# A scan that begins on 20 of 26 projected tiles, with the other six projected in pieces between its levels

## The chip, the cores and the metric

One core of a Trainium2 chip runs the whole program. The metric is the device time of one execution in microseconds; smaller is better.

## The reference, cut to what matters

One layer of a streaming encoder on 512 frames of 1024 channels, all in float32. Its computation:

```python
h = rms_norm(x, norm_mix_g)
p = h @ w_in                                  # 1024 -> 3328 columns: 26 tiles of 128
y_conv = short_conv_mixer(p[..., :1536])      # u, gate, c: 12 tiles
y_rwkv = rwkv7_mixer(p[..., 1536:])           # r, k, v: 12 tiles; two tiles of low rank inputs (wa, g)
x = x + concat(y_conv, y_rwkv) @ w_out
x = x + moe_ffn(rms_norm(x, norm_ffn_g))      # router, top 4 of 32 experts
return rms_norm(x, norm_final_g)

# short_conv_mixer: y = gate * conv3(c * u), then RMS over each group of 64 channels, times a gain
# rwkv7_mixer, per head of 64 channels and per frame t:
sa = state @ (-kk_t)
state = state * w_t + outer(sa, kk_t * a_t) + outer(v_t, k_t)
o_t = state @ r_t
# o is normed per head, gets gn_w, gn_b and a bonus term, and is multiplied by a gate g
```

The mixer reads earlier frames only. The recurrence is computed exactly, in another form (below).

## The kernel before

Five engines run instruction streams of their own, written out by hand in one function (`build`), and meet at semaphores. `fills` plans which bank of PSUM (eight banks) each product goes to; `fill(name)` makes TensorE wait until the bank's previous content was evacuated, and `filled(engine, name)` makes a reader wait until it is full. No scheduler is at work: the order on an engine is the order of the code.

**Projections.** The frames are normed and transposed (`hT`). Weights arrive two tiles at a time in four buffers; a tile is eight matmuls of 128x512 (line 1451, sixteen instructions, as a float32 matmul is two), evacuated by ScalarE (`evacuate_p`, line 611). All 26 tiles are projected ahead of the scan: r, k, v, wa, g, then u, gate and c of the convolution. Between tiles stand small products: from the low rank inputs (line 1437), and sums over heads (line 1398). VectorE makes the scan's inputs out of the tiles: token shift, decay, a long reciprocal (line 908), and at last four products with exponentials, after which it raises `cm_ready`.

**The scan.** The 512 frames are eight chunks of 64, handled in four pairs (`cp` 0 to 3, called blocks here). Each chunk needs the inverse of a triangular 64x64 matrix per head, which is built in five levels. One level is: X products (`level_x`, line 1493), ScalarE copies them (line 695), U products (`level_u`, line 1504), VectorE adds them (line 845) and transposes the sum (line 986). GpSimd multiplies a mask onto a matrix for every level (line 508). TensorE fills the time between with products that other parts need (`products`, line 1474), the state update of the previous pair (`chunk_in`, `chunk_state`), its output and the norm of the output two pairs back. All these are of 64x64 float32, 16 matmuls or 32 instructions a group. `products` alternates over all four quarters of the array; `level_x` and `level_u` finish one chunk, on two quarters, then the other.

**The convolution.** GpSimd computes it between the masks of the first two to three blocks, in 16 pieces of two instructions (`conv_piece`, lines 455 to 472). Its sums of squares are packed on TensorE (line 1407, in block 2), spread again with four products (lines 1627 and 1648, in block 3), and GpSimd multiplies the inverse in (`conv_norm`, lines 491 and 493) after its last mask.

**The tail.** After the last block TensorE runs the last two chunks' state and output, interleaved with the output projection (`project`, line 1668): four row tiles of 128 frames by two column halves, eight matmuls each. VectorE adds x, norms, and transposed rows go to the router (lines 1709 and 1716). Meanwhile GpSimd splits the expert biases into bfloat16 parts (lines 518 to 525), as soon as the scan's output is complete and the biases have arrived.

**The experts.** Routing tables are built, GpSimd gathers rows, and 32 experts follow, each with 12 MB of weights streamed in (gate-up products on line 1782, down products on line 1832).

Two lines matter for the start of the scan. GpSimd sets the first state to zero once the weight ring's first buffer is done with, and TensorE's first product waits for that as well as for VectorE's inputs:

```python
pool.memset(state[0], 0.0)
pool.drain().then_inc(init_done, 1)
...
pe.wait_ge(cm_ready, 1)
pe.wait_ge(init_done, 2)
```

## Time and profile before

| what | value |
|---|---|
| median of three runs | 1542.72 us (1538.22 to 1548.15) |
| the profiled execution: its time, its span | 1542.35 us, 1540.4 us |
| TensorE busy | 1390.7 us, 90% of the span |
| VectorE, ScalarE, GpSimd busy | 488.6, 192.7, 271.3 us |
| first projection matmul | 21.03 us |
| first product of the scan | 220.47 us |
| first level product of the blocks 0 to 3 | 223.98, 249.96, 283.32, about 319.25 us |
| first product of the tail | 351.79 us |
| last product of router logits | about 446.0 us |
| first expert weight matmul | 473.45 us |

Times inside the execution are counted from the span's start. PEld is TensorE's weight load, which overlaps its matmuls. A matmul's record reaches up to about 0.2 us over the start of the next one, so paces are read from consecutive starts, as the chain of waits gives them.

### The profile page before, as it was taken

The numbers are of one execution on the slowest core, as the hardware profiler recorded it, in microseconds if no ns is written. First come the engines' busy times: TensorE is split into PE (matmuls) and PEld (weight loads), VectorE is DVE, ScalarE is ACT, GpSimd is POOL, SyncE is SP. The second block draws the span as 40 slices with busy tenths as digits, with TensorE's granted clock in tenths as the row PEclk, the third lists the DMA queues.
The fourth block names the chain that finished last, engine by engine and source line by source line (L and its number), as shares of the span: only waits on it lengthen the run. The fifth ranks groups of instructions, "written<-read, shape, count | busy, mean of one in ns | idle before, by whom it ended". The sixth has DMA issues, their size and how long they took to land.

```text
span 1540.4 us, 26576 instructions
## 1 busy us (share of the span) xinstructions
PE 1390.7 (90%) x10000; PEld 549.8 (36%) x10001; DVE 488.6 (32%) x1124; ACT 192.7 (13%) x346; POOL 271.3 (18%) x205
## 2 busy tenths in 40 slices
PE   6999987889756989999999999899989899999993
PEld 3444447775432323332322333232323222322320
DVE  1124546563444223222223222222322222322311
ACT  3003312331110000000010000000000000100012
POOL 0000028531501112111111121121112111111210
PEclk9999999999987999999999999999999999999996
DMA  8221010002567999999999999999999999999913
GB/s 333 77 82 55 28 55 5 4 3 47 207 251 314 366 414 415 408 415 414 415 411 373 393 407 414 413 408 413 416 414 415 411 414 413 415 407 395 391 55 125
DMA packets 75021, 454.79 MB, mean 295 GB/s; under 512 B 12670, under 2 KB 12670, under 8 KB 24048
## 3 DMA queue, kind: packets, MB, share of 16 engines
q1 hardware_dynamic: 63184, 432.90, 68.8%
q0 software_dynamic: 10624, 16.80, 4.6%
q10 hardware_dynamic: 1152, 4.19, 0.7%
q8 instruction: 48, 0.79, 0.2%
q14 instruction: 13, 0.11, 0.0%
HBM read 443.75 MB, written 16.84 MB: 299 GB/s over the span
## 4 chain that ended last, share of the span: by engine, by line
PE 60%; issue 17%; DMA 15%; DVE 3%; POOLq 1%; DVEq 1%; ACT 1%; POOL 1%; ACTq 0%; SPq 0%
PE psum L1782 21%; PE psum L1832 12%; DMA weight_ring<-in_w_gu 12%; PE psum L1789 7%; PE psum L1840 4%; PE psum L1668 3%; DMA work_area<-h_scratch,rows_to_gather 3%; DVE work_area L845 1%; PE psum L1767 1%; PE psum L1493 1%; PE psum L1806 1%; PE psum L1474 1%; PE psum L1504 1%; PE psum L1769 1%; PE psum L1796 1%
## 5 line engine op out<-in xcount | busy, mean ns | idle before, releaser
L1782 PE MATMUL psum<-weight_ring,work_area 128*64 128x512 f32 x2048 | 470.7, 606 | 29.5 <-DMA weight_ring<-in_w_gu 24.4
L1782 PEld LDWEIGHTS psum<-weight_ring,work_area 128*64 128x64 f32 x2048 | 139.6, 138 | 331.3 <-issue 281.5
L540 POOL DMA_INDIRECT sum_scratch<-work_area,rows_to_add x32 | 51.8, 1620 | 837.3 <-DVE tail_sums L853 449.0
L849 DVE TENSOR_SCALAR work_area<-psum 128x512 f32<-128x512 f32 (+1 forms) x48 | 31.6, 686 | 502.1 <-PE psum L1806 258.3
L1451 PE MATMUL psum<-work_area,weight_ring 128*128 128x512 f32 x416 | 183.1, 598 | 5.2 <-issue 2.7
L1789 PE MATMUL psum<-weight_ring,work_area 128*32 128x512 f32 x1024 | 123.1, 598 | 0.0
L1832 PE MATMUL psum<-weight_ring,work_area 128*64 128x512 f32 x512 | 122.9, 618 | 0.0
L1832 PE MATMUL psum<-work_area 128*64 128x512 f32 x512 | 122.1, 614 | 0.0
L1451 PEld LDWEIGHTS psum<-work_area,weight_ring 128*128 128x128 f32 x416 | 78.7, 192 | 108.8 <-issue 108.8
L771 ACT ACTIVATE work_area<-psum 128x512 f32<-128x512 f32 x32 | 19.1, 597 | 625.1 <-PE psum L1806 327.1
L536 POOL DMA_INDIRECT work_area<-h_scratch,rows_to_gather x62 | 64.1, 1033 | 37.5 <-DVEq L1212 18.9
L1832 PEld LDWEIGHTS psum<-weight_ring,work_area 128*64 128x64 f32 x512 | 34.3, 140 | 75.9 <-issue 75.2
L1832 PEld LDWEIGHTS psum<-work_area 128*64 128x64 f32 x512 | 34.2, 140 | 75.9 <-issue 75.4
L790 ACT ACTIVATE work_area<-psum,work_area 128x512 f32<-128x512 f32 x32 | 22.0, 687 | 305.2 <-PE psum L1840 200.9
L853 DVE SCALAR_TENSOR_TENSOR tail_sums<-psum,work_area 64x512 f32<-64x512 f32 x16 | 11.9, 743 | 151.5 <-ACT work_area L792 151.5
L1789 PEld LDWEIGHTS psum<-weight_ring,work_area 128*32 128x32 f32 x1024 | 26.7, 109 | 90.2 <-issue 90.2
L1668 PE MATMUL psum<-weight_ring,work_area 128*128 128x512 f32 x128 | 56.5, 596 | 0.0
L540 POOL DMA_INDIRECT sum_scratch<-tail_sums,rows_to_add x32 | 45.0, 1406 | 9.8 <-issue 9.8
L849 DVE TENSOR_SCALAR work_area<-iota_tables,work_area 128x256 bf16<-128x256 f32 x136 | 43.8, 382 | 0.0
L845 DVE TENSOR_TENSOR work_area<-psum,channel_params 128x512 f32<-128x512 f32 x74 | 38.8, 566 | 14.5 <-PE psum L1769 13.4
L1767 PE MATMUL psum<-tables,work_area 128*128 128x128 f32 x132 | 23.1, 303 | 20.3 <-DMA work_area<-h_scratch,rows_to_gather 20.3
L845 DVE TENSOR_TENSOR work_area<-work_area 128x512 f32<-128x512 f32 (+4 forms) x65 | 40.2, 639 | 3.9
(219 smaller groups left out, 1209.6 us busy)
## 6 DMA issues: line engine op xcount, KB each, us to landing
weight_ring<-in_w_gu SPq DMA_DIRECT2D x256, 1024.0 KB, 21.5
weight_ring<-in_w_down SPq DMA_DIRECT2D x64, 1024.0 KB, 20.6
work_area<-in_w_down SPq DMA_DIRECT2D x64, 1024.0 KB, 20.1
weight_ring<-in_w_in SPq DMA_DIRECT2D x13, 1024.0 KB, 5.0
work_area<-in_x SPq DMA_DIRECT2D x8, 512.0 KB, 5.0
weight_ring<-in_w_out SPq DMA_DIRECT2D x1, 4096.0 KB, 25.3
h_scratch<-work_area ACTq DMA_DIRECT2D x4, 512.0 KB, 7.4
sum_scratch<-work_area ACTq DMA_DIRECT2D x4, 512.0 KB, 9.3
```

Of the source, the lines that this page charges most:

```text
L536: pool.indirect_dma_start(xg, None, src, bass.IndirectOffsetOnAxis(ap=rows, axis=0), bounds_check=2 * T - 1, oob_is_err=False).then_inc(s_ ...
L540: pool.indirect_dma_start(dst, bass.IndirectOffsetOnAxis(ap=rows, axis=0), y, None, bounds_check=2 * T - 1, oob_is_err=False, compute_op=A ...
L790: last = nc.scalar.activation(y_a, bank(7), ACT.Copy, scale=gate_tab[:, 0, col])
L845: return nc.vector.tensor_tensor(out, a, b, op)
L849: return nc.vector.tensor_scalar(out, a, s1, None, op0)
L1451: last = mm(bank(b), wbuf[g % 4][:, k, m0:m0 + P], hT[:, k, :], start=(k == 0), stop=(k == KD - 1))
L1668: last = mm(bank(b), y_tiles[k][:, a * P:(a + 1) * P], wout_sb[:, k, n * 512:(n + 1) * 512], start=(k == 0), stop=(k == KD - 1))
L1767: nc.tensor.transpose(bank(5, k * P, (k + 1) * P), piece(xg_a, k, UP_ROWS), ident)
L1782: last = mm(half(f, c), xi_a[:, k, :], wgu_sb[:, k, c0:c0 + 512], start=(k == 0), stop=False, skip_group_check=True)
L1789: last = mm(quarter(q, 2), xi_b[:, k, :], wgu_sb[:, k, q * 512:(q + 1) * 512], start=(k == 0), stop=False, skip_group_check=True)
L1832: last = mm(half(f, 7), actT_a[:, k, :], wdn[h][:, k, f * 512:(f + 1) * 512], start=False, stop=(k == KD - 1), skip_group_check=True)
L1840: last = mm(quarter(q, 4), actT_b[:, k, :], wdn[h][:, k, f * 512:(f + 1) * 512], start=(k == 1), stop=(k0 == KD - 2), skip_group_check=True)
```

## The change

The projected tiles get a new order (`ORDER`): wa, g, k, r, v, then u, gate and c for each quarter of the convolution in turn. Only the first 20 (`NEARLY`) are projected ahead of the scan. The weights of the other six are loaded early into a place of their own (`late`), and TensorE projects them in 24 pieces of two matmuls (`late_piece`), at the ten places a block that `between(cp, slot)` marks, one in front of each half level: ten in block 0, ten in block 1, four in block 2. In block 3 four such places hold the first quarter row of the output projection instead (`project(0, 0, ...)`).

What goes with it:

- VectorE prepares the inputs in the order in which tiles come; the small products of line 1437 and 1398 move ahead.
- GpSimd runs the first eight convolution pieces ahead of the memset of the first state, after tiles 17 and 20, and the other eight in blocks 1 to 3 (`CONV_AT`). The norms of the first three quarters move into the scan (`NORM_AT`).
- The convolution's squares are summed and spread by one product with `head_ones` for each quarter (`CONV_SUMS`); VectorE inverts 128x512 values in halves (`conv_inverse`), where it inverted 128x512 values in quarters once for all.
- `level_x` and `level_u` take both chunks in turn and use all four quarters of the array; for that VectorE's transposition of the second chunk swaps the halves, in two instructions.
- The products QB come earlier; all groups of `products` now share PSUM banks 4 and 5, bank 6 holds single ones, bank 7 the late tiles. The copy of `tm_a` moves from VectorE to ScalarE.
- The bias `gn_b` is added to the bonus term once, ahead of the scan.
- In the tail the output projection stands in halves of four matmuls between the steps of the last chunks, and each transposed row tile follows sooner.
- The output weights are loaded when all tiles are projected; the second expert's down weights wait for the first gather.

```diff
+ORDER = (Q_WA, Q_G, *range(Q_K, Q_K + NJ), *range(Q_R, Q_R + NJ), *range(Q_V, Q_V + NJ),
+         *(q + j for j in range(NJ) for q in (Q_U, Q_B, Q_C)))
+NEARLY = 20
+N_CONV0 = 14
+NGP = NEARLY // GQ
+PIECES = 4
...
-        CONV_SUM_AT = 2
-        LORA_AT, NORM_AT = 8, 10
+        LORA_AT, KK_AT, BONUS_AT = 2, 4, 7
+        CONV_SUMS = {(0, 0): 0, (0, 2): 1, (2, 2): 2, (3, 2): 3}
...
-                    sp.dma_start(wout_sb, w_out.rearrange("(k p) n -> p k n", p=P)).then_inc(ld_wout, 16)
-
-            sp.wait_ge(w_used[0], 4)
+                    for n in range(NG - NGP):
+                        sp.dma_start(late[n], w_in[NGP + n]).then_inc(ld_late, 16)
+
+            sp.wait_ge(p_ready, NQ)
+            sp.dma_start(wout_sb, w_out.rearrange("(k p) n -> p k n", p=P)).then_inc(ld_wout, 16)
...
             sp.wait_ge(acc_set, 16 * NT)
+            sp.wait_ge(s_gath, 32)
             for k in range(KW):
                 down_chunk(1, k, 1)
...
-            pool.wait_ge(w_used[0], 4)
-            pool.memset(state[0], 0.0)
-            pool.drain().then_inc(init_done, 1)
...
-            pool.wait_ge(p_ready, NQ)
+            for j in range(2):
+                pool.wait_ge(p_ready, N_CONV0 + 3 * (j + 1))
+                for piece in range(4):
+                    conv_piece(4 * j + piece)
+            pool.wait_ge(w_used[0], (NGP + 3) // 4)
+            pool.memset(state[0], 0.0)
+            pool.drain().then_inc(init_done, 1)
             pool.wait_ge(cm_ready, 1)
+            CONV_AT = {7: (8,), 8: (9,), 9: (10,), 10: (11,), 13: (12,), 14: (13, 14), 15: (15,)}
+            NORM_AT = {3: 0, 5: 1, 16: 2}
...
-                    for n in range(step * 8 // 7, min((step + 1) * 8 // 7, 4 * NJ)):
+                    for n in CONV_AT.get(step, ()):
+                        if n % 4 == 0:
+                            pool.wait_ge(p_ready, N_CONV0 + 3 * (n // 4 + 1))
                         conv_piece(n)
-            for j in range(NJ):
-                conv_norm(j)
+                    if step in NORM_AT:
+                        conv_norm(NORM_AT[step])
+            conv_norm(NJ - 1)
...
+                for q in range(c + 1):
+                    rows = half_of(q) if c else slice(0, P)
+                    to = half_of(1 - q) if c else slice(0, P)
+                    last = nc.vector.transpose(TI[cp % 2][to, c, :, :].rearrange("p j t -> p (j t)"),
+                                               UI[cp % 2][rows, c, :, :].rearrange("p j t -> p (j t)"))
...
+            def conv_inverse(j, n):
+                if n == 0:
+                    dve.wait_ge(conv_root, j + 1)
+                z = pT[:, Q_C + j, n * 256:(n + 1) * 256]
+                last = nc.vector.reciprocal(z, z)
+                if n == 1:
+                    last.then_inc(conv_inv, 1)
+
+            CONV_INV = {(sc, sl + 1 + n): (j, n) for (sc, sl), j in CONV_SUMS.items() for n in range(2)}
...
+            def late_piece(n):
+                i, k0 = NEARLY + n // PIECES, n % PIECES * 2
+                b = fill(("p", i)) if k0 == 0 else fills["p", i][0]
+                m0 = i % GQ * P
+                for k in (k0, k0 + 1):
+                    last = mm(bank(b), late[i // GQ - NGP][:, k, m0:m0 + P], hT[:, k, :], start=(k == 0),
+                              stop=(k == KD - 1), skip_group_check=True)
+                if k0 == KD - 2:
                     last.then_inc(full[b], 1)
...
-                    b = fill((("X", lev), cp, c))
-                    for j in range(NJ):
+                b = [fill((("X", lev), cp, c)) for c in range(2)]
+                for j in range(NJ):
+                    for c in range(2):
                         for q in range(2):
-                            last = mm(cell_out(b, q, j), LB[(cp * NLEV + lev) % 2][half_of(q), c, j, :],
+                            last = mm(cell_out(b[c], q ^ c, j), LB[(cp * NLEV + lev) % 2][half_of(q), c, j, :],
                                       UI[cp % 2][half_of(q), c, j, :], start=True, stop=True)
...
+            MIX_ORDER = (4, 5, 6, 7, 0, 1, 2, 3)
+
+            def project(a, n, first_k, last_k):
+                if first_k == 0:
+                    b = fill(("x2", a, n))
+                else:
+                    b = fills["x2", a, n][0]
+                for step in range(first_k, last_k):
+                    k = MIX_ORDER[step]
+                    if a == 0 and n == 0 and k < NJ:
+                        pe.wait_ge(conv_done, k + 1)
...
+            def between(cp, slot):
+                if cp < 2 or (cp == 2 and slot < 4):
+                    late_piece(cp * 10 + slot)
+                if cp == last_cp and slot in (3, 5, 7, 9):
+                    if slot == 3:
+                        pe.wait_ge(ld_wout, 16)
+                        pe.wait_ge(y_ready, 1)
+                    project(0, 0, slot - 3, slot - 1)
...
             chunk_in(NCH - 2)
+            project(0, 1, 0, 4)
             o_bank = fill(("o", NCH - 2))
             out_of_keys(NCH - 2, o_bank, True)
             out_of_state(NCH - 2, o_bank, False)
+            chunk_state(NCH - 2)
             scan_squares_sum(last_cp - 1)
+            project(0, 1, 4, KD)
```

How instructions move, in three places. TensorE at the start of the scan; `chunk_masks,work_area` is a product that turns a tile frame-major, `psum<-weight_ring 64x64` a level product. Before:

```order
L1451 MATMUL psum<-work_area,weight_ring 128x512 x48
L1474 MATMUL psum<-work_area 64x64 x32
L1493 MATMUL psum<-weight_ring 64x64 x16
L1474 MATMUL psum<-chunk_masks,work_area 64x64 x16
L1504 MATMUL psum<-weight_ring 64x64 x16
L1474 MATMUL psum<-work_area 64x64 x16
L1493 MATMUL psum<-weight_ring 64x64 x16
L1504 MATMUL psum<-weight_ring 64x64 x16
L1515 MATMUL psum<-weight_ring 64x64 x16
```

And now (line 1490 is `late_piece`, 1668 a sum for the convolution, 1530 and 1543 the two halves of a level):

```order
L1480 MATMUL psum<-work_area,weight_ring 128x512 x48
L1510 MATMUL psum<-work_area 64x64 x32
L1530 MATMUL psum<-weight_ring 64x64 x16
L1510 MATMUL psum<-chunk_masks,work_area 64x64 x16
L1668 MATMUL psum<-work_area,tables 128x512
L1490 MATMUL psum<-work_area,weight_ring 128x512 x2
L1543 MATMUL psum<-weight_ring 64x64 x16
L1510 MATMUL psum<-work_area 64x64 x16
L1490 MATMUL psum<-work_area,weight_ring 128x512 x2
L1530 MATMUL psum<-weight_ring 64x64 x16
L1490 MATMUL psum<-work_area,weight_ring 128x512 x2
L1543 MATMUL psum<-weight_ring 64x64 x16
```

A piece of two matmuls of 128x512 now stands ahead of each half level. The row of 48 is the last six tiles ahead of the scan in both: tiles 21 to 26 before, 15 to 20 now.

GpSimd ahead of the scan and in its first levels. Before, from the memset of the state on:

```order
L449 MEMSET weight_ring 128x256
L508 ISA
L508 TENSOR_TENSOR weight_ring<-weight_ring,chunk_masks 128x512
L455 TENSOR_TENSOR work_area<-work_area 128x512
L457 TENSOR_SCALAR work_area<-work_area,channel_params 128x512
L508 TENSOR_TENSOR weight_ring<-weight_ring,chunk_masks 128x512
L463 TENSOR_SCALAR weight_ring<-work_area,channel_params 128x512
L465 TENSOR_TENSOR work_area<-work_area,weight_ring 128x511
L508 TENSOR_TENSOR weight_ring<-weight_ring,chunk_masks 128x512
```

And now, from the fifth convolution piece on (line 503 is the memset, 517 the mask, 492 and 494 the norm of the convolution's first quarter):

```order
L456 TENSOR_TENSOR work_area<-work_area 128x512
L458 TENSOR_SCALAR work_area<-work_area,channel_params 128x512
L464 TENSOR_SCALAR conv_lagged<-work_area,channel_params 128x512
L466 TENSOR_TENSOR work_area<-work_area,conv_lagged 128x511
L464 TENSOR_SCALAR conv_lagged<-work_area,channel_params 128x512
L466 TENSOR_TENSOR work_area<-work_area,conv_lagged 128x510
L471 TENSOR_TENSOR work_area<-work_area 128x512
L473 TENSOR_TENSOR work_area<-work_area 128x512
L503 MEMSET weight_ring 128x256
L517 TENSOR_TENSOR weight_ring<-weight_ring,chunk_masks 128x512 x4
L492 TENSOR_TENSOR work_area<-work_area 128x512
```

The memset has gone behind the pieces, and the first levels have masks only, until a norm stands among them.

TensorE from the first step of the tail on. Before (line 1668 is the output projection, 1548 to 1581 the last chunks, 1403 to 1427 norms and gate):

```order
L1548 MATMUL psum<-weight_ring 64x64 x8
L1581 MATMUL psum<-weight_ring 64x64 x8
L1571 MATMUL psum<-work_area,weight_ring 64x64 x8
L1407 MATMUL psum<-work_area,tables 128x128 x4
L1668 MATMUL psum<-weight_ring,work_area 128x512 x8
L1563 MATMUL psum<-weight_ring 64x64 x16
L1427 MATMUL psum<-work_area,lora_up 128x128 x4
L1581 MATMUL psum<-weight_ring 64x64 x8
L1668 MATMUL psum<-weight_ring,work_area 128x512 x8
```

And now (line 1649 is the output projection, 1588 to 1621 the last chunks, 1431 to 1455 norms and gate):

```order
L1588 MATMUL psum<-weight_ring 64x64 x8
L1649 MATMUL psum<-weight_ring,work_area 128x512 x4
L1621 MATMUL psum<-weight_ring 64x64 x8
L1611 MATMUL psum<-work_area,weight_ring 64x64 x8
L1603 MATMUL psum<-weight_ring 64x64 x16
L1435 MATMUL psum<-work_area,tables 128x128 x4
L1649 MATMUL psum<-weight_ring,work_area 128x512 x4
L1621 MATMUL psum<-weight_ring 64x64 x8
L1588 MATMUL psum<-weight_ring 64x64 x8
L1455 MATMUL psum<-work_area,lora_up 128x128 x4
```

A projection of eight matmuls has become two of four, with steps of the last chunks between.

## Rows read from the trace of the kernel before

**Rows 1.** The page, part 1: busy time, share of the span and instructions.

```profile
PE 1390.7 (90%) x10000; PEld 549.8 (36%) x10001; DVE 488.6 (32%) x1124; ACT 192.7 (13%) x346; POOL 271.3 (18%) x205
```

**Rows 2.** Windows by stage: length, busy time of each engine, granted clock, DMA.

```profile
223.98:249.96 25.98, 18.02 (x711) 17.02 (x713) 13.89 (x34) 7.07 (x19) 23.96 (x18) 1.00 0.12 46
249.96:283.32 33.36, 26.16 (x900) 23.55 (x897) 18.13 (x40) 9.03 (x23) 24.80 (x19) 0.90 0.02 4
283.32:319.25 35.93, 30.94 (x932) 27.17 (x934) 21.56 (x47) 11.99 (x27) 14.28 (x11) 0.95 0.02 4
319.25:351.79 32.54, 30.03 (x868) 25.50 (x867) 21.27 (x44) 11.75 (x27) 14.59 (x11) 1.00 0.01 3
351.79:446.00 94.21, 81.04 (x435) 46.13 (x434) 36.21 (x48) 10.90 (x21) 24.36 (x7) 0.96 0.39 144
```

**Rows 3.** Timeline, VectorE and TensorE, to 222 us: start, length, instruction, idle before.

```profile
176.17 12.95 DVE L908 RECIPROCAL weight_ring<-weight_ring 128x2048 f32<-128x2048 f32 x1
...
208.32 8.90 DVE L845 TENSOR_TENSOR work_area<-work_area,weight_ring 128x2048 f32<-128x2048 f32 x4 [12.01 <-ACT weight_ring L645]
...
205.82 13.97 PE L1451 MATMUL psum<-work_area,weight_ring 128*128 128x512 f32 x32 [0.26 <-issue]
...
220.47 1.16 PE L1474 MATMUL psum<-work_area 64*64 64x64 f32 x64 [0.67 <-POOLq L450]
```

**Rows 4.** Chain of waits in the first block: start, length, what.

```profile
224.06 1.30 POOLq L456
...
227.12 1.25 POOL weight_ring L508
...
239.59 1.24 POOLq L454
```

**Rows 5.** Chain of waits, prices of kinds of matmul.

```profile
253.69 0.47 PE psum L1474 x30
...
254.16 0.93 PE psum L1493 x32
...
304.95 3.67 PE psum L1407 x8
...
318.20 1.06 PE psum L1403 x2
...
331.38 1.91 PE psum L1627 x4
...
356.62 6.87 PE psum L1668 x16
```

**Rows 6.** Timeline, VectorE at the end of block 1.

```profile
272.25 0.98 DVE L845 TENSOR_TENSOR weight_ring<-weight_ring,psum 128x256 f32<-128x256 f32 x2 [2.33 <-PE psum L1504]
...
273.37 2.60 DVE L845 TENSOR_TENSOR weight_ring<-weight_ring,chunk_masks 128x256 f32<-128x256 f32 x2
...
276.06 0.77 DVE L986 STREAM_TRANSPOSE weight_ring<-weight_ring 128x256 f32<-128x256 f32 x2
```

**Rows 7.** Timeline, TensorE in the tail.

```profile
416.19 3.62 PE L1716 MATMUL psum<-work_area 128*32 128x128 f32 x16 [7.72 <-DVEq L1082]
...
419.74 14.14 PE L1668 MATMUL psum<-weight_ring,work_area 128*128 128x512 f32 x32
...
436.13 1.93 PE L1716 MATMUL psum<-work_area 128*32 128x128 f32 x16 [1.38 <-DVEq L1082]
```

**Rows 8.** Timeline, VectorE in the tail.

```profile
401.56 7.77 DVE L845 TENSOR_TENSOR work_area<-work_area,channel_params 128x512 f32<-128x512 f32 x2
```

**Rows 9.** Chain of waits ahead of the experts.

```profile
462.36 6.77 DMA work_area<-h_scratch,rows_to_gather
...
473.45 1.97 PE psum L1782 x3
```

**Rows 10.** Timeline of SyncE's DMA issues ahead of the experts.

```profile
457.47 2.04 SPq L389 DMA_DIRECT2D work_area<-in_w_down  x4
...
477.17 41.50 SPq L384 DMA_DIRECT2D weight_ring<-in_w_gu  x16
```

415 lines of the change are left out of this document (210 added, 205 removed).

## Prediction

> **What bounds the kernel now.** I read the page first: TensorE is busy for 90% of the span [rows 1]. Two thirds of that is the expert part; the change leaves its instructions alone, so it moves only with the moment at which it starts, 473.45 us, with its first weight matmul [rows 9]. Everything is decided ahead of that. The windows by stage [rows 2] split it: projections up to 220 us, four blocks of the scan (two chunks each, 26.0, 33.4, 35.9 and 32.5 us from first level to first level), and 94.2 us from the scan's last part to the last router logits. TensorE is busy without a gap in the projections, in the scan it is so for 105 of 127.8 us, and in the first block GpSimd is busy for 24.0 of 26.0 us. The chain of waits shows the last thing word by word: between two levels of the first block stand GpSimd's convolution instructions [rows 4].
>
> **Ahead of the scan.** Two tiles take 13.97 us and 0.26 us of gap [rows 3], 7.11 us a tile, so six fewer take 42.7 us from the 220.47 us at which the scan's first product ran: 177.8 us. Is the scan's input ready by then? In the new order the last value tile is number 14, so it leaves TensorE at about 131 us (36.8 us, six pairs of 14.23, and 9.1 us of side products). After it VectorE has one shift and two short groups of products, some 9 us, waits for ScalarE's last exponential (evacuated tile 15 is ahead of it: 144.7 us) and takes 8.90 us for the four long products [rows 3]: about 154 us. The long reciprocal (12.95 us [rows 3]) now lies over tiles 8 to 13. So 24 us of slack: the reordering itself costs nothing.
> What is late next is GpSimd. It now runs eight convolution pieces ahead of the memset on which TensorE's first product waits, and the second four need tile 20, evacuated 0.6 us after the last projection, at 178.4 us. Four pieces took 224.06 to 239.59 us with three masks of 1.25 us among them [rows 4]: 11.8 us. So the memset ends near 190.9 us and the first product runs at 191.1, not 177.8: **12 us of the 43 are lost to that wait**, and its end finds a TensorE that was idle. After 7.72 us idle its instructions took 3.62 us where the same took 1.93 us [rows 7]; I put 1.5 us for that. Gain up to the first level: 29.4 − 1.5 = **27.9 us** (26 with 2 us more of half clock, 41 if TensorE did not wait).
>
> **The scan.** First TensorE's own work, at the pace of consecutive starts. Level products take 0.93 us for 32 instructions, products that walk all four quarters of the array 0.47 us [rows 5]. Block 0 has ten groups of levels (9.3 us), nine of the second kind (4.2) and 2.3 us of key products; block 1 has 6.5 us of state, output and mean more, block 2 another 6.8 of statistics and convolution sums, block 3 nearly the same: 15.8, 22.3, 29.1 and 28.3 us, 95.5 together, of 127.8; the other 32.3 us are waits and half clock.
> The levels now walk all four quarters too: 40 × 0.46 = **−18.4 us** of work. They had two, so 0 would be the other end.
> Late projection pieces: 24, each two matmuls of 128x512 (four instructions). In bulk four cost 6.87 / 4 = 1.72 us; between small products the same shape cost 1.91 us [rows 5]. I take 1.91, as that row stands in the same place: **+45.8 us**. The Trainium skill's page "TensorEngine Tiling (Array Packing)", section Key Properties, says that a change of tiling mode drains the engine; it speaks against putting pieces there. By the bulk price the pieces would be 41.3 us, and the time 4.5 us less; the row agrees with the page.
> Four pieces of output projection enter block 3: +7.6 us. Convolution sums go from 3.67 and two of 1.91 us [rows 5] to four of about 1.06: −3.3 us. Sum of work: 95.5 − 18.4 + 45.8 + 7.6 − 3.3 = 127.2 us.
> Then the waits that stay. A half level now lasts at least about 1.7 us from its products to the next ones (0.7 for the products, 0.98 for two evacuations by VectorE [rows 6] or as much by ScalarE), since both chunks are waited for; with a piece in it TensorE has 2.9 us or more, so these waits are filled. Not filled are: (a) block ends: from the last level product 0.7, then VectorE's two adds 0.98, the diagonal added (2.60 us beside GpSimd, perhaps 0.9 alone), three transposes at 0.39 (the second chunk's is now two) and a copy of 0.8 [rows 6], 4.8 us with sequencing, against 3.3 us of work with a piece, 1.4 us without: 1.5, 2.5 and 4 us for blocks 0, 1 and 2. (b) the reciprocals of the convolution stand in VectorE's queue ahead of masks and copies that TensorE waits for; 256 columns cost 12.95 / 8 = 1.6 us: about 1.3 in block 0's second level, 1.6 at the ends of blocks 0 and 2. (c) a normalisation on GpSimd (two instructions as long as one piece, 2.9 us) ahead of block 0's last mask: 1.4 us. (d) in block 3 the last quarter of the first output projection waits for the last one: 1.7 us until the adds are done, 1.6 reciprocal, 3.3 normalisation with gaps, less 1.8 us of own work: 5 us idle, then 2 us at the end and 1.5 us of half clock. With 1.5 us of half clock elsewhere: about 22 us. Scan: 127.2 + 22 = 149, against 127.8: **+21 us**. The waits can be 8 (a and c hidden) to 30.
>
> **The tail.** Half products of the output projection now stand between the scan's last steps. Counting the order: 56 steps of 0.86 us (64 less the eight moved, 6.9 us), 12.7 us of other products, 2.9 us until the last chunk's reciprocal, 5.8 us for the first two row tiles' transposition and logits and 3.6 for waits in them, and 10.3 us for the last two. That makes 83.5 us from the sixth chunk to the last logits, where it was 94.2 [rows 2]: **−10.7 us**. Half comes from work moved into block 3. The rest is that the first transposed rows no longer wait 7.72 us [rows 7] behind VectorE's gate, whose two products took 7.8 us while GpSimd split the biases [rows 8]; in the new order 14 us of projection covers them. Between 3 and 15 us.
>
> **Start of the experts.** The second expert's down weights were issued at 457.47 us, ahead of the first gather [rows 10], and that gather needed 6.77 us from 462.36 [rows 9]. They now wait for the gather. Nothing in the trace shows the gather alone; it lies between nothing and 6.77 us, and I take half, since it shared its time with one other transfer: 3.3 us earlier. But 4 MB then start some 9 us later, and the second expert's weights, issued at 477.17 us [rows 10], queue behind them. Between the gather's landing at 469.1 and that issue nothing was under way, 8 us of room, so most of the delay fits: **−3 us**, between +3 and −7.
>
> **Sum.** −27.9 + 21 − 10.7 − 3 = −20.6 us, on the profiled execution's 1542.35 us (span 1540.4); the median of the runs is 1542.72, so the two stand alike. **Forecast 1522 us.** Small edits (the bias added once on VectorE, 1.7 us in slack; the chunk copies moved to ScalarE, which is busy for 12 of 36 us [rows 2]; the later load of the output weights, wanted some 25 us after its issue) I cost at nothing: if the last were late, block 3 would wait.
>
> **Rivals.**
> *The waits are swallowed.* TensorE's queue is filled, GpSimd has almost left the first block, so only some 10 us of waits stay in the scan: 1522 − 12, less 3 to 5 of the tail: 1506 us. For it: in block 1 11 us of waits lay open and pieces fit any of them. Against: the ends (a) are chains on VectorE that no piece shortens. 0.24.
> *The gain is eaten.* The waits in the scan make 30 us instead of 22, and the tail gives 5 instead of 11 because GpSimd's bias work, starting at the same distance from the last output, meets VectorE again: 1534 us, no change that can be told. For it: two products at 7.8 us [rows 8]. 0.16.
> *Half clock.* Mechanism: the 13 us of idling ahead of the scan drop the clock, and small products with pieces between them do not bring it back. Place: block 0 and on. Every us of TensorE work at half clock adds one. Up to 20 us of it the change still wins; beyond 36 us, all of block 0's work, it is slower than before by 1%: at two blocks' worth, 70 us, 1590. Against: after the wait at 416 us the next 32 instructions ran in 14.1 us, full speed [rows 7]; and the granted clock was 1.00 in block 0 [rows 2], though entered warm. For it: 0.90 and 0.95 in blocks 1 and 2 [rows 2]. The skill's page "TensorE: Matmul & The Clock Gate", part 1, has the throttled state as the default that activity releases, which leaves the case open. 0.06.
> *It does not do what it says:* late weights or output weights not there in time, or a bank of PSUM shared by too many (all products are on one pair now) so that each waits for an evacuation: 1540 to 1565 us. 0.06.
> Forecast with its own range 1514 to 1530: 0.48.
>
> **Numbers.** Range of eight in ten: 1503 to 1537. A measurement here can tell about 1%, 15.4 us, so faster means below 1527.3: most of the forecast's case (0.43) and the first rival, 0.67. Within 1%: the rest of the forecast, the second rival, a little of the others, 0.23. Slower 0.10.
>
> **What would show it.** In the profile after: first small product at 191 us with an idle of 12 to 13 us ahead of it and GpSimd as its releaser (if it is at 178, the time is 12 us better); pieces at 1.91 us per four; levels at half of their pace; blocks of 38, 39, 36 and 36 us; a wait of about 5 us in block 3 for the convolution's last normalisation; the first expert matmul 21 us earlier, with an expert part as long as before. The forecast is wrong if the blocks come out near 33 us, or if clock or expert part differ.

## The result: 0.8% slower, since the scan grew by 60 us and not by 21

The changed kernel takes 1555.72 us (median of 12 runs, 1551.83 to 1563.63), the kernel before 1544.60 us beside it: a ratio of 1.0084, 95% interval 1.0061 to 1.0107. The forecast was 1522 us, the range 1503 to 1537. It is a change within 1%, which had a chance of 0.23, but with the other sign than any case of the forecast but the two last rivals. The profiled execution took 1562.08 us (span 1560.4), 6 us above the median, and the one before 1542.35: 20 us apart, where the medians are 11 apart. Of the changed kernel's 12 executions six lie between 1551.8 and 1554.1 us and five between 1561.3 and 1563.6; the profiled one is of the longer ones, so some 9 us of the differences below belong to the two executions and not to the kernels.

The windows by stage of the changed kernel; columns as in [rows 2]:

```profile
192.41:239.05 46.64, 39.63 (x750) 23.41 (x754) 22.79 (x42) 11.57 (x26) 13.12 (x10) 0.87 0.01 2
239.05:283.82 44.77, 41.79 (x944) 26.93 (x940) 18.85 (x43) 11.47 (x28) 17.19 (x13) 0.92 0.01 3
283.82:335.44 51.62, 38.45 (x941) 29.34 (x940) 26.91 (x51) 11.96 (x29) 19.71 (x15) 0.83 0.32 125
335.44:380.09 44.65, 35.83 (x878) 26.07 (x877) 23.00 (x44) 10.71 (x26) 6.63 (x5) 0.84 0.01 3
380.09:470.65 90.56, 77.28 (x419) 43.74 (x418) 38.03 (x43) 11.01 (x21) 24.06 (x6) 0.93 0.41 152
```

The first number behind a stretch is its length, the next TensorE's busy time, and the third from the end the granted clock. Against [rows 2]: the first level product comes 31.6 us earlier (192.4 for 224.0), the four blocks take 187.7 us in place of 127.8, the tail 90.6 for 94.2. The logits end at 470.65, the first expert matmul is at 493.67:

| stage | predicted | measured |
|---|---|---|
| up to the first level product | −27.9 | −31.6 |
| scan, four blocks | +21 | +59.9 |
| tail | −10.7 | −3.6 |
| logits to first expert matmul | −3 | −4.4 |
| experts | 0 | −0.2 |
| sum | −20.6 | +20 |

The scan's term missed by 39 us, the tail's by 7, and the scan's alone turns the sign. The entry went as forecast. TensorE's timeline (start, length, instruction, idle before and its releaser):

```profile
188.20 1.99 PE L1510 MATMUL psum<-work_area 64*64 64x64 f32 x64 [13.01 <-POOLq L504]
192.41 1.14 PE L1530 MATMUL psum<-weight_ring 64*64 64x64 f32 x32 [2.23 <-POOL weight_ring L517]
```

The reader is to see the 13.01 us of waiting for GpSimd's memset (12 to 13 predicted), and that the 64 instructions then take 1.99 us, where before they took 1.16 [rows 3]: the granted clock from 187 to 192.41 us is 0.50, the lower level, 1.2 GHz.

Where do the 39 us more in the scan lie? At the end of block 0, three engines in one order of time:

```profile
229.64 0.98 DVE L857 TENSOR_TENSOR weight_ring<-weight_ring,psum 128x256 f32<-128x256 f32 x2 [5.04 <-PE psum L1543]
230.76 1.75 DVE L1038 RECIPROCAL work_area<-work_area 128x256 f32<-128x256 f32 x1
232.43 1.79 DVE L857 TENSOR_TENSOR weight_ring<-weight_ring,chunk_masks 128x256 f32<-128x256 f32 x2
234.32 1.37 DVE L1007 STREAM_TRANSPOSE weight_ring<-weight_ring 128x256 f32<-128x256 f32 x3
232.68 1.26 POOL L492 TENSOR_TENSOR work_area<-work_area 128x512 f32<-128x512 f32 x1 [4.80 <-DVE work_area L1038]
234.11 1.56 POOL L494 TENSOR_SCALAR work_area<-work_area,channel_params 128x512 f32<-128x512 f32 x1 [0.17 <-issue]
236.48 1.13 PE L1567 MATMUL psum<-weight_ring 64*64 64x64 f32 x32 [3.86 <-DVE weight_ring L999]
```

VectorE's reciprocal for the convolution's second quarter stands between the last level's adds and the next block's diagonal; as it ends, GpSimd begins the normalisation, and beside that the diagonal takes 1.79 us. TensorE waits 3.86 us and returns at half clock (0.50 granted from 236.4 to 239.0 us; 1.13 us for a group that takes 0.69 in block 3 of e10). In block 2 TensorE stands still twice in the middle of a group, where nothing is waited for:

```profile
308.21 0.29 PE L1603 MATMUL psum<-weight_ring 64*64 64x64 f32 x2
310.10 1.14 PE L1603 MATMUL psum<-weight_ring 64*64 64x64 f32 x30 [1.61 <-issue]
317.02 0.58 PE L1510 MATMUL psum<-work_area 64*64 64x64 f32 x10 [2.78 <-issue]
```

In block 3 the predicted wait for the last normalisation is there (4.64 us, 5 predicted), and in the tail one that was not predicted. TensorE, then VectorE:

```profile
370.44 2.07 PE L1649 MATMUL psum<-weight_ring,work_area 128*128 128x512 f32 x2 [4.64 <-POOLq L495]
422.05 1.32 PE L1448 MATMUL psum<-work_area,tables 128*128 128x128 f32 x8 [4.34 <-issue]
...
418.82 2.24 DVE L861 TENSOR_SCALAR work_area<-work_area,statistics 128x1024 f32<-128x1024 f32 x1
420.98 0.94 DVE L964 RECIPROCAL work_area<-work_area 128x128 f32<-128x128 f32 x1
```

The spread product (L1448) needs the reciprocal of 420.98, and that stands in VectorE's queue behind a row norm (2.24 us) and a residual, though ScalarE had its root at 413.79. The profile names no releaser; that it is this reciprocal follows from its end at 421.92, and e10 confirms it.

### The profile page after: what moved, and what is told of

Read it like the earlier page. It is cut to its first block, busy times and chain, and to the rows that moved or that the text cites. A ratio compares the mean times of both kernels' runs of the same rounds, so it can differ in the third digit from the quotient of the medians.

```text
span 1560.4 us, 26595 instructions
## 1 busy us (share of the span) xinstructions
PE 1394.9 (89%) x9992; PEld 541.7 (35%) x9993; DVE 510.0 (33%) x1140; ACT 195.1 (13%) x353; POOL 271.1 (17%) x205
## 4 chain that ended last, share of the span: by engine, by line
PE 73%; DMA 15%; DVE 4%; issue 3%; POOLq 1%; ACT 1%; DVEq 1%; POOL 1%; SPq 0%; ACTq 0%
PE psum L1850 21%; PE psum L1900 12%; DMA weight_ring<-in_w_gu 12%; PE psum L1480 9%; PE psum L1857 7%; PE psum L1908 4%; PE psum L1649 4%; DMA work_area<-h_scratch,rows_to_gather 3%; PE psum L1490 3%; PE psum L1510 1%; PE psum L1835 1%; PE psum L1874 1%; PE psum L1543 1%; PE psum L1530 1%; DVE weight_ring L857 1%
## 5 line engine op out<-in xcount | busy, mean ns | idle before, releaser
L861 DVE TENSOR_SCALAR work_area<-psum 128x512 f32<-128x512 f32 (+1 forms) x48 | 31.6, 685 | 501.4 <-PE psum L1874 257.7
L1480 PE MATMUL psum<-work_area,weight_ring 128*128 128x512 f32 x320 | 139.6, 594 | 4.1 <-DVE work_area L861 2.5
L1480 PEld LDWEIGHTS psum<-work_area,weight_ring 128*128 128x128 f32 x320 | 60.1, 190 | 82.6 <-issue 82.6
L1649 PE MATMUL psum<-weight_ring,work_area 128*128 128x512 f32 x128 | 63.1, 641 | 7.0 <-POOLq L495 4.6
L865 DVE SCALAR_TENSOR_TENSOR conv_lagged<-psum,work_area 64x512 f32<-64x512 f32 x16 | 11.9, 743 | 152.0 <-ACT work_area L804 152.0
L857 DVE TENSOR_TENSOR work_area<-work_area 128x512 f32<-128x512 f32 (+4 forms) x65 | 48.2, 762 | 3.9
L1490 PE MATMUL psum<-work_area,weight_ring 128*128 128x512 f32 x96 | 49.3, 637 | 0.0
L552 POOL DMA_INDIRECT sum_scratch<-conv_lagged,rows_to_add x32 | 45.0, 1405 | 9.8 <-issue 9.8
## 6 DMA issues: line engine op xcount, KB each, us to landing
weight_ring<-in_w_down SPq DMA_DIRECT2D x64, 1024.0 KB, 20.6
```

What stands on the lines that cost most here:

```text
L552: pool.indirect_dma_start(dst, bass.IndirectOffsetOnAxis(ap=rows, axis=0), y, None, bounds_check=2 * T - 1, oob_is_err=False, compute_op=A ...
L857: return nc.vector.tensor_tensor(out, a, b, op)
L861: return nc.vector.tensor_scalar(out, a, s1, None, op0)
L1480: last = mm(bank(b), wbuf[g % 4][:, k, m0:m0 + P], hT[:, k, :], start=(k == 0), stop=(k == KD - 1))
L1490: last = mm(bank(b), late[i // GQ - NGP][:, k, m0:m0 + P], hT[:, k, :], start=(k == 0), stop=(k == KD - 1), skip_group_check=True)
L1649: last = mm(bank(b), y_tiles[k][:, a * P:(a + 1) * P], wout_sb[:, k, n * 512:(n + 1) * 512], start=(step == 0), stop=(step == KD - 1), ski ...
```

## The experiments

Theory B, once the result was known: before the change TensorE was not the bound of the scan. A chain over VectorE, ScalarE and GpSimd was; the change made that chain longer, and so neither the shorter level products nor pieces in the gaps came out as counted. Theory A: TensorE's own work is what counts, and it was mispriced or ran at half clock. All ratios are to the kernel before, on the same chip; the brackets are 95% intervals.

### The parts of the change alone

**e1_levels4_in_before.** The kernel before with the new form of the levels only:

```diff
-                for c in range(2):
-                    b = fill((("X", lev), cp, c))
-                    for j in range(NJ):
+                b = [fill((("X", lev), cp, c)) for c in range(2)]
+                for j in range(NJ):
+                    for c in range(2):
```

(and so in `level_u`, with the transposition of the second chunk in two instructions).

> The kernel before with one part of the change: level products over all four quarters, both chunks in turn, and the second chunk's transposition in two halves. Theory A (the new form of the levels is good, its 18 us less of TensorE work come out where TensorE bounds): scan 5 to 12 us shorter than 127.8 us, total about 1536 us. Theory B (the new form makes each half level wait for both chunks and adds a transposition, and that is what stretched the scan): scan 5 to 15 us longer, total 1550 to 1560 us.

Measured: 1552.31 us, ratio 1.0049 [1.0027, 1.0071], 8 us slower. Its first three blocks, to be read against 25.78, 33.49 and 35.94 us of the kernel before (cut at the first level products, 0.2 us beside [rows 2]):

```profile
224.29:253.20 28.91, 18.48 (x703) 17.08 (x705) 16.53 (x40) 7.07 (x19) 26.16 (x20) 0.76 0.11 41
253.20:286.96 33.76, 23.59 (x906) 20.54 (x904) 19.96 (x45) 9.02 (x23) 22.17 (x18) 0.90 0.02 4
286.96:326.39 39.43, 28.82 (x932) 24.44 (x931) 24.63 (x51) 11.99 (x27) 14.40 (x11) 0.95 0.01 3
```

TensorE is busy for 18.5 of 28.9 us in block 0, at a clock of 0.76: less work and more time, 102.1 us for the three blocks against 95.2 (and 93.9 in e4 below, whose scan is that of the kernel before). TensorE's second products of a level now wait for ScalarE's copy, 4.7, 2.2 and 1.0 us in the three blocks, where before no such wait shows. What I had entered as −18.4 us costs time where TensorE has slack. That is theory B.

**e2_late_ahead.** The kernel after, with all 24 late pieces ahead of the scan:

```diff
+            for n in range(PIECES * (NQ - NEARLY)):
+                late_piece(n)
             pe.wait_ge(ld_pack, 16)
...
-                if cp < 2 or (cp == 2 and slot < 4):
-                    late_piece(cp * 10 + slot)
```

(The pieces also use the banks of the other tiles.)

> The changed kernel, but the 24 late pieces run all together ahead of the scan; the rest of the change stays. Theory A (the pieces between the levels, with the half clock that goes with their place, stretched the scan from 127.8 to 187.7 us): the first product of the scan at about 219 us and the scan near 125 us, total about 1528 us. Theory B (the form of the levels and the shared banks stretched it): only the pieces' own 46 us leave the scan, it takes about 142 us, total about 1543 us.

Measured: 1566.16 us, ratio 1.0124 [1.0091, 1.0156]. Both theories missed the size. Its first three blocks:

```profile
219.94:259.84 39.90, 24.80 (x705) 19.86 (x707) 23.06 (x42) 10.39 (x24) 13.13 (x10) 0.68 0.37 149
259.84:294.18 34.34, 25.92 (x907) 22.74 (x904) 19.13 (x43) 9.70 (x25) 16.95 (x13) 0.80 0.02 4
294.18:336.69 42.51, 29.20 (x926) 25.10 (x925) 27.78 (x51) 11.38 (x28) 19.76 (x15) 0.86 0.01 3
```

Without any piece they take 116.7 us where they took 95.2 before the change: 21 us more. TensorE is idle for 36.8 of the 116.7 us, before for 20.1 of the 95.2, and its clock is lower in every block: the other engines' chain is longer by itself. The 24 pieces (45.8 us) then add 26 us in the profiled after (143.0), so about 20 us of them were hidden.

**e8_two_late.** 24 tiles ahead, 8 pieces in the scan.

```diff
-NEARLY = 20
+NEARLY = 24
```

(and a list of the eight places: four in block 0, two each in blocks 1 and 2).

> The kernel after with 24 of 26 tiles ahead of the scan: 8 pieces are left in it, at 8 places of blocks 0 to 2, instead of 24. Ahead of the scan 4 tiles more are 28.4 us, less the 13 us wait that they cover: first product at about 204 us, +16. In the scan 16 pieces fewer are 30.6 us less work. Theory A (pieces cost their whole length in the scan, since the waits are not where they stand): 1541, between 1537 and 1545. Theory B (without the pieces TensorE waits instead and its clock falls, as with all pieces ahead of the scan, 1566): 1552 or more.

Measured: 1557.87 us, ratio 1.0098 [1.0065, 1.0130]: the case B. The blocks take 42.2, 35.1 and 47.3 us (124.6): 16 pieces fewer are 30.6 us less work and 18 us less time. Kernels with 0, 8 and 24 pieces in the scan have ratios of 1.0124, 1.0098 and 1.0084, whose intervals overlap: moving all 46 us of pieces into the scan saved 6 us by the ratios.

**e3_levels2.** The kernel after with the old form of the levels (the diff of e1 reversed).

> The changed kernel with the level products and transpositions of the kernel before (two quarters, one chunk after the other). Theory A (TensorE's work bounds the scan): 18 us more of work, total 1570 to 1575 us by the profile's 1560. Theory B (the waits for both chunks bound it): shorter by 5 to 15 us, total 1545 to 1555 us.

Measured: 1565.2 us, ratio 1.0132 [1.0101, 1.0164]. TensorE is busier in blocks 0 to 2 (123.4 us, after 119.9) and its clock higher (0.95, 1.00 and 0.90 for 0.87, 0.92 and 0.83). By the ratios it is 7 us slower than after, with intervals that just overlap; in the two profiled executions its three blocks are the shorter ones, 140.2 us to 143.0. So here the new form seems to gain, with pieces between the levels, and it loses in e1, without them; e14 below has the two forms side by side.

**e4_gather_first.** The kernel before, with one line of the change:

```diff
             sp.wait_ge(acc_set, 16 * NT)
+            sp.wait_ge(s_gath, 32)
```

> The kernel before, with one wait added: the second expert's down weights are loaded after the first gather. The gather took 6.77 us before and 2.17 us in the changed kernel. If the expert part follows TensorE's start: 4.6 us faster than before, ratio 0.997. If it follows the DMA queues, whose 4 MB start 8 us later: between no change and 3 us slower.

Measured: 1539.33 us, ratio 0.9972 [0.9952, 0.9992]. The gather in the chain of waits, which took 6.77 us [rows 9]:

```profile
461.32 2.26 DMA work_area<-h_scratch,rows_to_gather
```

It takes 2.26 us when no weights are under way. This term was right, and it is a gain of its own.

### Clock or chain?

**e5_warm_start** fills the 13 us wait with 13 products that nobody needs:

```diff
+            pe.wait_ge(free[6], fills['conv', 0][1] - 1)
+            for _ in range(13):
+                mm(bank(6), head_ones, hT[:, 0, :], start=True, stop=True)
             pe.wait_ge(cm_ready, 1)
             pe.wait_ge(init_done, 2)
```

> The kernel after, with 13 matmuls of 128x512 that compute nothing needed (into bank 6) in TensorE's 13 us wait ahead of the scan, so that the scan is entered by a busy TensorE. Theory A (the clock that the wait takes away is missing in block 0): the first 64 products run in 1.16 us and not 1.99, the granted clock of block 0 rises from 0.87 to near 1.00, and the time falls by 1 + up to 6 us, to about 1549 from 1555.7. Theory B (the clock falls by the small gaps inside the scan, whatever came before): the first products are quick, block 0 keeps a clock below 0.92, and the time changes by 1 us or less.

Measured: 1558.95 us, ratio 1.0101 [1.0048, 1.0154]. The first products take 1.16 us, as both say, but block 0 still has a clock of 0.89 and takes 45.8 us. The cold entry was worth 1 us, as theory B has it. The first product runs at 190.26 us, 2 us later than in after, as the last tiles ended later; the gain does not show in the time.

**e7_no_gaps** also fills the ends of the blocks and the wait for the last normalisation:

```diff
             def solved_keys(cp):
+                stand_in(cp, (4, 2, 5, 1)[cp])
```

> The kernel after, with matmuls that compute nothing needed in five waits of TensorE: 13 ahead of the scan, 4, 2, 5 and 1 at the ends of the blocks, 4 in the wait for the last convolution normalisation; each of 0.9 to 1 us. Theory A (half clock, begun by those waits, is what makes the scan 20 us longer than its work and waits): granted clocks of blocks 0 to 3 rise from 0.87, 0.92, 0.83, 0.84 to 0.97 or more, and the time falls by 12 to 20 us, to 1536 to 1544. Theory B (the clock only follows how little TensorE has to do between short gaps, and a faster TensorE then waits longer): the clocks rise by less than half of what is missing or the idle time grows instead, and the time is within 4 us of 1555.7.

(`stand_in` runs so many products of 128x512 into the bank that u0 gets next.) Measured: 1556.95 us, ratio 1.0071 [1.0045, 1.0097], the time of after. Its first three blocks and one line of its chain of waits:

```profile
193.66:238.38 44.72, 41.34 (x755) 22.47 (x757) 23.00 (x42) 11.54 (x26) 13.09 (x10) 0.92 0.01 2
238.38:280.34 41.96, 40.90 (x952) 25.64 (x948) 18.84 (x43) 11.50 (x29) 17.19 (x13) 1.00 0.02 4
280.34:326.27 45.93, 36.92 (x951) 26.25 (x950) 26.97 (x51) 11.96 (x29) 19.72 (x15) 1.00 0.37 140
...
479.69 6.63 issue
```

The clock is full in blocks 1 and 2, the three blocks take 132.6 us, 10.4 less than in after, and the last logits end at 457.4, 13 us before the profiled after and 8 before e5. Then TensorE stands for 6.63 us ahead of the first expert matmul with nothing to wait for (0.93 in after), and the expert part is 1.8 us longer. So the half clock did cost 8 us or more ahead of the experts, but this kernel does not show it in the time.

**e12_no_gaps_late_down** is e7 and tests that stall: the second expert's down weights come only when the first expert has begun.

```diff
             sp.wait_ge(s_gath, 32)
+            sp.wait_ge(gu_used[0], 1)
```

> e7_no_gaps (TensorE's waits filled with matmuls that nobody needs), with the second expert's 4 MB of down weights issued only when TensorE has used the first eighth of the first expert's weights. In e7 the last router logits ended 13.3 us earlier than in the profiled run of after, but the first expert matmul only 7.4, since TensorE stood still for 6.63 us with nothing to wait for while those 4 MB were under way. Theory F (that stall is instruction fetch behind the 4 MB): the stall falls to about 1 us and the time by 5 to 6 us, from 1557 to about 1551. Rival (the stall is something else, or the fetch is then missed inside the first expert): no change within 2 us.

Measured: 1559.09 us, ratio 1.0071 [1.0047, 1.0095]. The stall shrinks to 4.25 us and does not go, though no bulk load is under way: one packet of each of the two instruction queues and a few of the next gather lie in it. In the 24 us ahead of after's first expert matmul there is no instruction packet. The whole gains nothing, since the expert part, whose second down weights now come late, is 4.5 us longer than in e7. Beside the transfer the stop was 2.4 us longer. In both kernels TensorE goes on 1.45 us after the packet of queue q8 has ended (482.30 to 483.56 us here, 485.01 the next product). That the stop is the fetch of instructions, due here because the added products moved the code, is what the packets suggest; no run proved it.

### The waits, one by one

**e6_conv_inside** takes the 13 us wait away: the second quarter's pieces go into block 0, its sum and normalisation into block 1.

```diff
-            for j in range(2):
+            for j in range(1):
                 pool.wait_ge(p_ready, N_CONV0 + 3 * (j + 1))
...
-            CONV_AT = {7: (8,), 8: (9,), 9: (10,), 10: (11,), 13: (12,), 14: (13, 14), 15: (15,)}
-            NORM_AT = {3: 0, 5: 1, 16: 2}
+            CONV_AT = {0: (4,), 1: (5,), 2: (6,), 3: (7,), 7: (8,), 8: (9,), 9: (10,), 10: (11,), 13: (12,), 14: (13, 14), 15: (15,)}
+            NORM_AT = {3: 0, 8: 1, 16: 2}
...
-        CONV_SUMS = {(0, 0): 0, (0, 2): 1, (2, 2): 2, (3, 2): 3}
+        CONV_SUMS = {(0, 0): 0, (1, 0): 1, (2, 2): 2, (3, 2): 3}
```

> The kernel after, with the second quarter's four convolution pieces moved from ahead of the first state's memset into the four first levels of block 0, its sum into block 1's first level and its normalisation to step 8. GpSimd's wait ahead of the scan goes. Theory A (that wait costs its full length, and GpSimd has room in block 0, where a level lasts 8 us): first scan product at 175 to 178 us instead of 188.2, idle ahead of it below 2 us, block 0 as long as before or shorter by the warm start: 1543, between 1540 and 1546. Theory B (GpSimd's pieces delay its masks in block 0 as they did in the kernel before): block 0 is 4 to 8 us longer, 1549 or more.

Measured: 1538.5 us, ratio 0.9971 [0.9946, 0.9995], 17 us better than after and more than the wait. The first products run at 177.55 us, 10.6 earlier, and block 0 is the surprise:

```profile
181.11:219.27 38.16, 34.82 (x744) 20.45 (x747) 18.69 (x40) 10.85 (x25) 20.91 (x16) 0.96 0.01 3
214.91 0.76 DVE L857 TENSOR_TENSOR weight_ring<-weight_ring,chunk_masks 128x256 f32<-128x256 f32 x2
```

It takes 38.2 us, the predicted 38, and the diagonal at its end 0.76 us, not 1.79.

**e13_second_quarter_later** separates the two causes: only the sum and the normalisation move, the 13 us wait stays (the lines `NORM_AT` and `CONV_SUMS` above).

> The kernel after, with the second quarter's sum of squares moved from block 0's third level to block 1's first, and with it VectorE's two reciprocals (behind the first two levels of block 1 instead of the last two of block 0) and GpSimd's normalisation (step 8 instead of 5). The wait of 13 us ahead of the scan stays. Theory C (block 0 was predicted at 38 and took 46.5 us, since at its end VectorE has 1.75 us of reciprocal and 1.79 instead of 0.76 us for a product beside GpSimd's normalisation, and the wait that follows takes TensorE's clock away): block 0 shortens by 5 to 8 us, and the time falls to 1548 to 1551. Rival (block 0 was long because its entry was cold, which e6_conv_inside removed as well): within 2 us of 1555.7.

```profile
192.39:231.28 38.89, 35.53 (x745) 20.85 (x747) 18.49 (x40) 10.87 (x25) 10.28 (x8) 0.94 0.01 3
```

Block 0 falls from 46.6 to 38.9 us with the same cold entry: theory C. The time is 1552.2 us, ratio 1.0064 [1.0041, 1.0087], 3 us less than after by the ratios where the block gives 7.7; the intervals leave room for up to 8. Block 1, where the two operations now stand, takes 44.4 us (after 44.8).

**e9_wout_spread** loads the output weights in four parts of 1 MB, against the stalls in block 2:

```diff
-            sp.wait_ge(p_ready, NQ)
-            sp.dma_start(wout_sb, ...).then_inc(ld_wout, 16)
+            for n in range(3):
+                sp.wait_ge(p_ready, NEARLY + 2 * n + 2)
+                wout_rows(n)
```

> The kernel after, with the 4 MB of output weights loaded in four parts of 1 MB (the last ahead of the scan, the others as soon as the late tiles under them are evacuated) instead of in one piece in block 2. Theory F (in block 2 TensorE's instruction fetch queues behind those 4 MB: in the trace of after it stands still for 1.61 and 2.78 us in the middle of groups, with nothing to wait for, and packets of the instruction queue lie in these stretches): the two stalls shrink to 1 us or less, block 2 shortens from 48.6 to 51.6 us by 3 to 6 us, and the time falls by 3 to 6 us. Rival (the stalls come from the order of the products, not from the transfer): the stalls stay, the time changes by 1 us or less.

Measured: 1560.62 us, ratio 1.0084 [1.0058, 1.0110]: nothing. One stall of 1.26 us is left and block 2 takes 48.6 us, but in e5 and e6, which load in one piece, it takes 48.6 as well, and two executions of one other kernel (e10 and e16 below) differ in the same way. So this proves nothing for the load. The theory fell.

**e10_tail** is e6 with the two waits ahead of and in the tail removed:

```diff
             scan_centre(last_cp)
+            scan_inverse(last_cp)
             residual(1, 1)
             second_norm(0)
-            scan_inverse(last_cp)
...
             chunk_in(NCH - 2)
+            project(0, 0, 6, KD)
             project(0, 1, 0, 4)
```

(and banks 1 and 7 exchanged for the output rows).

> e6_conv_inside, with two more edits: VectorE inverts the last root ahead of the last residual of the second row tile, not behind the first row norm, and the last two steps of the first output projection move from the end of block 3 behind the last chunk's first product, with banks 1 and 7 exchanged for it. If the waits of 4.6 us (for the last convolution normalisation) and 4.4 us (spread behind VectorE's row norm) are on the path, the time is 1532, between 1529 and 1535, against 1538.5. Rival: the first wait only moves (the same chain of normalisation is waited for a few us later) and the second is taken back, since VectorE's gate then meets GpSimd's bias work, as 7 to 9 us for two products: within 2 us of 1538.5.

Measured: 1531.67 us, ratio 0.9887 [0.9827, 0.9947]. From the first level of block 3 to the last logits it takes 126.3 us, e6 134.9 and e13, with the same instructions there as e6, 131.5; 1.65 us are left of the first wait and the second is gone. A new one stands further on: the first logits wait 6.90 us for VectorE, whose gate now runs earlier than the transposed rows. So the tail still has room.

**e11_all** adds the four parts of e9.

> e10_tail with the output weights in four parts as in e9_wout_spread. If the gains add: 3 to 6 us below e10_tail, so about 1528. If the fetch stalls only move to another place where 4 MB are under way, equal to e10_tail within 2 us.

Measured: 1531.69 us, ratio 0.9889 [0.9828, 0.9949]: equal to e10. One stop of 1.61 us is left in its block 2, and the block takes 51.7 us all the same.

**e16_tail_again** is e10 once more, **e14_tail_levels2** has the old form of the levels in it, and **e15_tail_filled** 1, 2, 4 and 1 stand-in products at the ends of the blocks. All three ran on one chip.

> e10_tail unchanged, for a narrower interval and beside the other kernels of this chip. If its first four runs were typical: 1529 to 1534 and a ratio near 0.989.

> e10_tail with level_x and level_u as before the change (one chunk, then the other, on two quarters; the second chunk's transposition in one instruction). Theory D (with a piece at each half level TensorE is the bound, so each us of its work counts; before the change the chain of evacuations was, so there the new form only lost, 8 us in e1): 5 to 9 us slower than e10_tail, about 1538. Rival (the old form keeps the clock higher and takes the loss back): within 2 us of e10_tail.

> e10_tail with matmuls that compute nothing needed in the waits at the ends of the blocks: 1, 2, 4 and 1. Theory A (those waits take the clock away: block 2 has 0.83, block 1 0.96): granted clock of block 2 at 0.95 or more, block 2 and the next one 4 to 7 us shorter, the time about 1526. Rival (as in e7_no_gaps: what the clock gives back is lost again ahead of the first expert or inside the experts): within 2 us of e10_tail.

| kernel | median | ratio to before |
|---|---|---|
| e16_tail_again | 1524.22 | 0.9891 [0.9857, 0.9925] |
| e14_tail_levels2 | 1537.08 | 0.9943 [0.9921, 0.9966] |
| e15_tail_filled | 1525.63 | 0.9891 [0.9862, 0.9920] |

The new form is worth 8 us by the ratios here, where pieces fill TensorE, and costs 8 in e1: theory D. The granted clocks of the blocks 0 to 2 are the same with both forms, 0.96, 1.00 and 0.89 in e16 and 0.96, 1.00 and 0.90 in e14. Filling the ends raises block 2's clock from 0.89 to 0.96 and brings nothing. The best version, 1.1% below the kernel before, is e10 = e16. Its block 2 in the two profiled executions, on two chips, e10 first:

```profile
264.01:315.98 51.97, 38.63 (x942) 29.41 (x941) 26.90 (x51) 11.96 (x29) 19.71 (x15) 0.83 0.32 124
```

```profile
260.60:307.90 47.30, 35.31 (x941) 27.02 (x940) 26.52 (x51) 11.98 (x29) 19.71 (x15) 0.89 0.36 136
```

The same instructions, 4.7 us apart: the first stood twice without a releaser (1.61 and 2.78 us, as after did), the second once (1.81). Such stops are at most a part of what parts the longer executions of a kernel from the shorter ones, as e11's block 2 shows. The clock is another: 0.83 and 0.89 here, 0.96 and 1.00 in block 1, and over blocks 0 to 2 the two executions of this one kernel are 5.9 us apart.

## Why the prediction was wrong

**Ahead of the scan: right.** 13.01 us of wait for 12 to 13, GpSimd the releaser, the cold start 1 us (e5) for 1.5. The four long VectorE products ran at 142.6 us, well ahead, and tile 20 was evacuated at 175.8 us for 178.4. But the wait was avoidable, which e6 shows.

**The scan: the step that failed.** Its term, +21 us, was TensorE's work (127.2 us) and a list of waits beside it, entered as 22 us (its items add up to 23.9) with 3 us of half clock among them. Measured, TensorE is busy for 155.7 us of the four blocks and idle for 32.0: 28 us more of the one, 10 of the other. For blocks 0 to 2 e7 takes this apart. The forecast had some 99 us of work and 14 of waits there; after has 119.9 busy and 23.2 idle, 30 us more together. e7 is busy for 119.2 us (41.34, 40.90 and 36.92), of which 11 stand-ins are 10 and half clock in block 0 up to 4, so its work is 105 us. By this estimate 14 of the 30 us are half clock, 9 are waits and 6 are work; some 6 us of clock and stops can be the execution's alone, as e10 and e16 show. Pieces did take 1.91 us.
The level term shows what went wrong. The −18.4 us for shorter levels were entered as time, though [rows 2] show TensorE busy for only 105 of 127.8 us before: work taken off an engine that waits is no gain. e1 measured +8 us for that term, and e16 against e14 −8 us, where pieces fill TensorE. e2, with no piece in the scan, has 21 us more over three blocks, idle time in the main, by which the blocks could not come out near 38, 39 and 36.
Of the waits named in that list, (a), the block ends, came to 3.9, 2.2 and 4.5 us for 1.5, 2.5 and 4. In block 0, (b), the reciprocals, was sized at 1.6 us at the end. In truth a reciprocal, a normalisation on GpSimd beside VectorE's diagonal and the half clock behind the wait together made 7.7 us (e13). The Trainium skill's page "SBUF — State Buffer" has VectorE and GpSimd share a pair of ports under an exclusive lock; the 1.79 us beside GpSimd against 0.76 without agree with it, as does 2.60 in [rows 6]. I had read that row and not asked where the next normalisation would stand. (d), the wait in block 3, was right: 4.64 us. Not on the list were the two stops in block 2, 4.4 us, and waits of 0.8 to 1.4 us that ScalarE ends, about 8 us over the scan.

**Half clock, sized at 3 us in the scan.** The granted clocks of 0.87, 0.92, 0.83 and 0.84 mean that some 51 us of the scan were at the lower of the two levels, 1.2 GHz and not 2.4 (26, 16, 34 and 32% of the blocks); if all of that had been work it cost 25 us, 18 of them in blocks 0 to 2, where the estimate above has 14. e7 took most of it away: its three blocks are 10.4 us shorter than in after and 6.8 shorter than in e5, and it had the logits 13 and 8 us earlier. Its idle time in the three blocks, with the stand-ins counted as idle, is 23.6 us for 23.2, so there the clock was a cost beside the waits and not one hidden in them. The rival "half clock" had the mechanism, but put it at the entry, where e5 found 1 us, and asked for 36 us of it; alone it does not turn the sign.

**The tail: mechanism right, a wait overlooked.** −3.6 for −10.7. The long gate products (9.49 us beside GpSimd) were covered by projections as forecast, and the 7.72 us wait of [rows 7] went. In its place came 4.34 us behind the row norm in VectorE's queue. e10, with this wait and the one in block 3 removed, is 8.5 us shorter from there to the logits than e6, and 5 us shorter than e13.

**The experts: right.** −4.4 for −3; e4 has it alone, 4 us by the ratio.

**Costed at nothing:** the later load of the output weights. e9 and e11 found no cost of it.

**Rivals.** "The waits are swallowed" was the wrong way round: the pieces were hidden by 20 us, but the waits they filled were partly new ones. "The gain is eaten" asked for 30 us of waits in the scan and 5 us from the tail; 32 and 3.6 came, though the tail's loss was the row norm and not GpSimd's bias work, and the half clock came on top. Of "It does not do what it says" no wait for weights showed in the scan; whether products on one pair of banks cost part of the 8 us of waits that ScalarE ends was not tested.

**Open:** what the stops without a releaser in TensorE's stream are; how the rest of the 21 us in e2 divides once the level form (7 us in e1's three blocks) and block 0's end are taken off; why the clock falls further in one execution than in another of the same kernel; and why e13's block does not reach the time in full.

## What to carry to other kernels

Before an engine's saved work is entered as time, ask whether it was the bound in that stretch: here it was busy for 18 of 26 us, the saving was nothing, and the new dependence (two chunks that are waited for together) was a loss of 8 us. Give idle time, clock and work a term each: the clock, put at 3 us, cost the most by the estimate above. Price every operation put into a queue by what stands behind it at that very place, most of all where GpSimd starts beside VectorE: one quarter's reciprocal and normalisation cost 7.7 us at a block's end and nothing visible one level later. A reordering that loses can hold gains: with three placements mended, this one is 1.1% faster than where it began, of which the wait for the gather alone (e4) is 0.3%.

## What the hardware showed that I had not expected

TensorE stopped in the middle of a group, with no semaphore to wait for: 1.00 us before the change, 1.26 to 2.78 in block 2, 4.25 and 6.63 us ahead of the first expert in e12 and e7, where stand-in products had been added far ahead. In these pairs the stops were longer with bulk loads under way (6.63 against 4.25, 2.78 against 1.26). A packet of an instruction queue near them says little by itself, as in the scan one of queue q8 comes every 4 to 9 us. But in all traces of this case together 27 stops of 1.00 us or more end 1.3 to 1.6 us after a q8 packet has ended: 1.49 and 1.44 us at after's two in block 2, 1.44 and 1.45 us at those of 4.25 and 6.63. The other waits of that length without a releaser, up to the first expert matmul, stand at three fixed places: at the first product behind the stand-ins, at the spread product behind the row norm, and at the first expert matmul, where it is about 1 us. The Trainium skill's page "Runtime: NRT & Kernel Launch", section Instruction fetch mechanics, has each engine's sequencer fetch its instructions by a DMA queue of its own, in blocks, mostly hidden. The packets agree with the queue; if the stops are the fetch, "hidden" did not hold at these places.

A granted clock of 1.00 in place of 0.92 and 0.83 in blocks 1 and 2 (e7) shortened them by 8.5 us together and changed the time of the whole by nothing that could be measured.
